# Attention with three units per branch instead of four query tiles, turned in 64-row halves

### Which function is being tuned?

```python
def masked_softmax(s, mask):
    p = jax.nn.softmax(jnp.where(mask, s.astype(jnp.float32), NEG_INF), axis=-1)
    return jnp.where(mask, p, 0.0)
...
        s = jnp.einsum('bthd,btkd->bthk', _rows(q, t0), ks) * scale
        mask = (sel <= qpos[None, :, None])[:, :, None, :]
        p = masked_softmax(s, mask).astype(vs.dtype)
        return jnp.einsum('bthk,btkd->bthd', p, vs)
...
        s = jnp.einsum('btkgd,btksd->btkgs', qr, ks) * scale
        p = masked_softmax(s, m_sel).astype(vs.dtype)
        o_slc = jnp.einsum('btkgs,btksd->btkgd', p, vs)
...
        s = jnp.einsum('btkgd,bskd->btkgs', qr, kw) * scale
        p = masked_softmax(s, m_win).astype(vw.dtype)
        o_win = jnp.einsum('btkgs,bskd->btkgd', p, vw)
```

### Which lines change?

A branch becomes three units: the query tile with 256 keys, the one with 512, and the ones with 128 and 384 side by side in one bank. The steps fall from 48 to 36, and the counts that semaphores carry on from are lowered to match (left out below). Each turn is done in two halves of 64 query rows, and each of the two PSUM banks takes the same half of both heads, so that ScalarE copies one half of both heads and VectorE the other. VectorE copies between its two mask passes, where it copied after both. Turns now wait for both copies of the unit before.

```diff
         QS = [M.f(512) for _ in range(2)]
         M.pos = HT1
         QS.append(M.f(512))
-        sm = M.f(3, 8)
+        sm = M.f(3, 16)
         M.pos = TM1
         Ebuf = [[M.f(512) for _ in range(4)] for _ in range(2)]
-        PTb = [[M.f(512) for _ in range(4)] for _ in range(2)]
+        PTall = M.f(2, 4, 512)
+        PTb = [[PTall[:, h, x, :] for x in range(4)] for h in range(2)]
         assert M.pos == HT1
         OAB = M.size - 8192 - (M.base + 4 * M.size - LINE_AT) % LINE // 4
         assert M.pos <= OAB
...
                 branches.append((4 + r, 1 + 2 * (r // 2) + br_, 4 + r, br_ == 0, br_ == 1, (r // 2, r % 2) if br_ == 0 else None, (1 + br_) * 8 + 2 * r))
         kvcols = [(KA, VA), (KVB + 256, KVB + 384), (KVB + 512, KVB + 640), (KVB + 320, KVB + 448), (KVB + 576, KVB + 704)]
         KVSET = [0, 1, 2, 0, 1]
-        NB = 4 * len(branches)
-        TILES = [0, 3, 1, 2]
+        UNITS = [(1,), (3,), (0, 2)]
+        NU = len(UNITS)
+        NB = NU * len(branches)
         TBK, OBK, PBK = [4, 5], 6, [2, 3] + 11 * [7]
 
-        preps = [("kv", 0, -1), ("q", 0, -1), ("q", 1, 0), ("q", 2, 2), ("q", 3, 5), ("kv", 1, 8), ("q", 4, 10), ("kv", 2, 13), ("q", 5, 18),
-                 ("kv", 3, 22), ("q", 6, 26), ("kv", 4, 30), ("q", 7, 34)]
+        preps = [("kv", 0, -1), ("q", 0, -1), ("q", 1, 0), ("q", 2, 1), ("q", 3, 3), ("kv", 1, 6), ("q", 4, 7), ("kv", 2, 9), ("q", 5, 13),
+                 ("kv", 3, 16), ("q", 6, 19), ("kv", 4, 22), ("q", 7, 25)]
         place = {(k, n): p for p, (k, n, _) in enumerate(preps)}
 
         def starting(i):
...
 
             k, n, _ = preps[p]
             if n >= 3:
-                e.wait_ge(*at("at_s", 8 * (kv_last(n - 3) if k == "kv" else q_last(n - 3)) + 8))
+                e.wait_ge(*at("at_s", 2 * NU * ((kv_last(n - 3) if k == "kv" else q_last(n - 3)) + 1)))
             e.wait_ge(*at("aq_tr", p + 1))
             e.tensor_copy(KS[KVSET[n]] if k == "kv" else QS[n % 3], bank[PBK[p]][:, :]).then_inc(sem("aq_lo"), 1)
 
-        def att_tile(k):
-
-            qt = TILES[k % 4]
-            return k // 4, qt, (qt + 1) * P, k % 4
+        def att_unit(k):
+
+            tiles, w = [], 0
+            for qt in UNITS[k % NU]:
+                tiles.append((qt, w, (qt + 1) * P))
+                w += (qt + 1) * P
+            return k // NU, tiles, w, k % 4
 
         def score_bank(k, h):
             return bank[2 * (k % 2) + h]
 
+        def turned_half(r):
+
+            return bank[TBK[r]][:, :].rearrange("p (h k q) -> p h k q", h=2, k=4)
+
+        def weights_half(r, x, n):
+
+            return PTall[:, :, x, :].rearrange("p h (k q) -> p h k q", k=4)[:, :, 0:n, 64 * r:64 * r + 64]
+
         def att_pv(e, k):
 
-            b, qt, w, x = att_tile(k)
+            b, tiles, _, x = att_unit(k)
             _, kv, pr, first, last, cmp_, _ = branches[b]
             o, c = bank[OBK], kvcols[kv][1]
             e.wait_ge(*at("at_h", k + 1))
             e.wait_ge(*at("at_l", k + 1))
-            if k % 4 == 0 and first:
+            if k % NU == 0 and first:
                 if pr > 0:
                     e.wait_ge(*at("at_ol", pr))
                 if cmp_:
                     e.matmul(o[:, :], BD[:, cmp_[0], cmp_[1], :], PTC[cmp_[0]], start=True, stop=False, skip_group_check=True)
-            for kt in range(qt + 1):
-                for h in range(2):
-                    m = e.matmul(o[64 * h:64 * h + 64, qt * P:qt * P + P], PJ[:, kt, c:c + 64], PTb[h][x][:, kt * P:kt * P + P],
-                                 start=kt == 0 and first and not cmp_, stop=kt == qt and last, skip_group_check=True)
+            for qt, a, _ in tiles:
+                for kt in range(qt + 1):
+                    for h in range(2):
+                        m = e.matmul(o[64 * h:64 * h + 64, qt * P:qt * P + P], PJ[:, kt, c:c + 64], PTb[h][x][:, a + kt * P:a + kt * P + P],
+                                     start=kt == 0 and first and not cmp_, stop=kt == qt and last, skip_group_check=True)
             m.then_inc(sem("at_pv"), 1)
 
         def att_products(i):
 
             k = i - 5
-            if k % 4 == 0:
+            if k % NU == 0:
                 return []
-            return [x for x in ((k - 1, k) if k % 4 == 1 else (k,)) if 0 <= x < NB]
+            return [x for x in ((k - 1, k) if k % NU == 1 else (k,)) if 0 <= x < NB]
 
         def att_outs(i):
 
             k = i - 5
-            return branches[k // 4][2] if 0 <= k < NB and k % 4 == 3 and branches[k // 4][4] else None
+            return branches[k // NU][2] if 0 <= k < NB and k % NU == NU - 1 and branches[k // NU][4] else None
 
         def att_o(pr):
             return (OA if pr < 4 else OB), pr % 4
         def tensor_attention(e):
             for i in range(NB + 5):
                 if i < NB:
-                    b, qt, w, x = att_tile(i)
+                    b, tiles, _, x = att_unit(i)
                     n, kv = branches[b][0:2]
-                    if i % 4 == 0:
+                    if i % NU == 0:
                         e.wait_ge(*at("aq_lo", max(place["q", n], place["kv", kv]) + 1))
                     if i >= 2:
                         e.wait_ge(*at("at_m", 2 * (i - 2) + 2))
-                    parts = [(0, w)] if w == P else [(0, w // 2), (w // 2, w)]
-                    for a, z in parts:
-                        for h in range(2):
-                            r = slice(64 * h, 64 * h + 64)
-                            m = e.matmul(score_bank(i, h)[:, a:z], QS[n % 3][r, qt * P:qt * P + P], KS[KVSET[kv]][r, a:z], start=True, stop=True, skip_group_check=True)
-                            if z == w:
-                                m.then_inc(sem("at_s"), 1)
+                    for qt, c0, w in tiles:
+                        parts = [(0, w)] if w == P else [(0, w // 2), (w // 2, w)]
+                        for a, z in parts:
+                            for h in range(2):
+                                r = slice(64 * h, 64 * h + 64)
+                                m = e.matmul(score_bank(i, h)[:, c0 + a:c0 + z], QS[n % 3][r, qt * P:qt * P + P], KS[KVSET[kv]][r, a:z], start=True, stop=True, skip_group_check=True)
+                                if (qt, c0, w) == tiles[-1] and z == w:
+                                    m.then_inc(sem("at_s"), 1)
                 k = i - 3
                 if 0 <= k < NB:
-                    b, qt, w, x = att_tile(k)
+                    _, _, w, x = att_unit(k)
+                    if k >= 1:
+                        e.wait_ge(*at("at_h", k))
+                        e.wait_ge(*at("at_l", k))
                     for h in range(2):
                         e.wait_ge(*at("at_p", 2 * k + h + 1))
-                        if k >= 1:
-                            e.wait_ge(*at(("at_h", "at_l")[h], k))
-                        for kt in range(qt + 1):
-                            m = e.transpose(bank[TBK[h]][:, kt * P:kt * P + P], Ebuf[h][x][:, kt * P:kt * P + P], ident)
-                        m.then_inc(sem("at_t"), 1)
+                        for n in range(w // P):
+                            for r in range(2):
+                                q = slice(64 * r, 64 * r + 64)
+                                m = e.transpose(turned_half(r)[:, h, n, :], Ebuf[h][x][q, n * P:n * P + P], ident[q, q])
+                                if h == 1 and n == w // P - 1:
+                                    m.then_inc(sem("at_t"), 1)
                 for k in att_products(i):
                     att_pv(e, k)
                 for p in starting(i):
             for i in range(NB + 5):
                 k = i - 3
                 if 0 <= k < NB:
-                    b, qt, w, x = att_tile(k)
+                    _, _, w, x = att_unit(k)
                     e.wait_ge(*at("at_t", 2 * k + 1))
                     if k >= 4:
                         e.wait_ge(*at("at_pv", k - 3))
-                    e.activation(PTb[0][x][:, 0:w], bank[TBK[0]][:, 0:w], ACT.Copy).then_inc(sem("at_h"), 1)
+                    e.activation(weights_half(0, x, w // P), turned_half(0)[:, :, 0:w // P, :], ACT.Copy).then_inc(sem("at_h"), 1)
                 if i < NB:
-                    b, qt, w, x = att_tile(i)
+                    _, tiles, _, x = att_unit(i)
                     for h in range(2):
-                        c = 2 * x + h
...
                     hi_to(e, CH["branch"] + HL)
 
         def vector_attention(e):
+            def lowered(i, h):
+                b, tiles, _, x = att_unit(i)
+                e.wait_ge(*at("at_s", 2 * i + h + 1))
+                if i >= 4 and h == 0:
+                    e.wait_ge(*at("at_t", 2 * (i - 4) + 2))
+                for j, (qt, a, w) in enumerate(tiles):
+                    c = 4 * x + 2 * j + h
+                    mask = DM[:, qt - 1, 0:w] if b < 4 and qt > 0 else Mc[:, 384 - qt * P:512]
+                    m = e.tensor_tensor_reduce(Ebuf[h][x][:, a:a + w], score_bank(i, h)[:, a:a + w], mask, 1.0, 3e38, ALU.add, ALU.min,
```

(54 more changed lines are left out.)

### What did one profiled run look like?

The page is one execution under the profiler, slowest core; times in us unless marked ns, Lnnn a source line. Parts: engine busy times, 40 slices in busy tenths (PEclk is TensorE's granted clock), DMA queues, the critical chain, the costliest instruction groups (busy, mean ns, idle before and its releaser), DMA issues.

```text
span 1929.4 us, 26958 instructions
## 1 busy us (share of the span) xinstructions
PE 1788.3 (93%) x10264; PEld 1413.8 (73%) x10264; DVE 1088.0 (56%) x2053; ACT 805.7 (42%) x1458; POOL 466.1 (24%) x539
## 2 busy tenths in 40 slices
PE   7999999997997772999999999999999999999997
PEld 6888767786554441877788888888876788888886
DVE  4558776565210105777565543487777566643487
ACT  3344476321333334556443222365557352222352
POOL 1019154201222211135100024400134100123401
PEclk9999999997999996999899999999999999999999
DMA  4244300376999995111137853374211238843473
GB/s 163 84 112 132 108 3 2 132 294 227 378 385 397 396 392 186 54 66 45 55 109 263 297 203 99 110 262 137 85 56 45 77 113 287 297 165 98 138 244 104
DMA packets 158375, 327.89 MB, mean 170 GB/s; under 512 B 13856, under 2 KB 94368, under 8 KB 145952
## 3 DMA queue, kind: packets, MB, share of 16 engines
q1 hardware_dynamic: 140240, 293.37, 43.5%
q10 hardware_dynamic: 12880, 24.33, 3.7%
q0 software_dynamic: 5120, 8.40, 1.3%
HBM read 294.59 MB, written 39.85 MB: 173 GB/s over the span
## 4 chain that ended last, share of the span: by engine, by line
PE 74%; DMA 10%; DVE 9%; issue 2%; ACT 2%; POOL 1%; PEld 1%; PEldq 0%; POOLq 0%; ACTq 0%; DVEq 0%; SPq 0%
PE b L626 20%; PE b L628 20%; PE b L627 20%; DMA m<-in_w_gate_up 7%; PE b L2203 3%; DVE m L2947 2%; DMA m<-in_w_down 1%; PE b L1576 1%; PE b L1619 1%; PE b L2775 1%; PE b L2228 1%; PE b L1608 1%; PE b L2743 1%; PE b L2757 1%; DMA m<-in_w_in 1%
## 5 line engine op out<-in xcount | busy, mean ns | idle before, releaser
L626 PE MATMUL b<-m,m 128*128 128x512 f32 (+3 forms) x2016 | 759.9, 377 | 10.7 <-DVE m L799 4.6
L628 PE MATMUL b<-m,m 128*128 128x512 f32 (+3 forms) x2016 | 751.5, 373 | 0.0
L627 PE MATMUL b<-m,m 128*128 128x512 f32 (+3 forms) x2016 | 751.4, 373 | 0.0
L612 DVE TENSOR_TENSOR m<-m,m 128x1024 fp32r<-128x1024 f32 (+2 forms) x254 | 311.0, 1238 | 333.0 <-ACT m L602 331.9
L626 PEld LDWEIGHTS b<-m,m 128*128 128x128 f32 x2016 | 381.6, 189 | 83.4 <-issue 7.9
L602 ACT ACTIVATE m<-m 128x1024 fp32r<-128x1024 f32 (+2 forms) x276 | 280.3, 1026 | 360.1 <-PE b L628 266.7
L628 PEld LDWEIGHTS b<-m,m 128*128 128x128 f32 x2016 | 381.3, 189 | 64.7
L627 PEld LDWEIGHTS b<-m,m 128*128 128x128 f32 x2016 | 381.7, 189 | 62.1
L2203 PE MATMUL b<-m,m 128*64 128x256 f32 x1024 | 125.5, 388 | 29.2 <-DMA m<-in_w_gate_up 27.9
L2302 DVE SCALAR_TENSOR_TENSOR m<-m,m,b 64x256 f32<-64x256 f32 x32 | 15.4, 482 | 216.0 <-ACT m L2287 216.0
L2203 PEld LDWEIGHTS b<-m,m 128*64 128x64 f32 x1024 | 73.2, 138 | 80.1 <-issue 38.3
(11 more groups left out here) (353 smaller groups left out, 2058.4 us busy)
## 6 DMA issues: line engine op xcount, KB each, us to landing
m<-in_w_gate_up SPq DMA_DIRECT2D x64, 1024.0 KB, 30.4
m<-in_w_gu SPq DMA_DIRECT2D x88, 512.0 KB, 4.4
m<-in_w_down SPq DMA_DIRECT2D x70, 512.0 KB, 6.3
m<-in_w_down SPq DMA_DIRECT2D x32, 1024.0 KB, 30.9
m<-in_w_in SPq DMA_DIRECT2D x48, 512.0 KB, 3.7
s_ws<-m SPq DMA_DIRECT2D x40, 512.0 KB, 3.5
m<-s_ws SPq DMA_DIRECT2D x40, 512.0 KB, 4.6
m<-in_w_in SPq DMA_DIRECT2D x20, 448.0 KB, 3.6
```

The source lines that it names most:

```text
L612: e.tensor_tensor(flat(wlo[HX[i]], i), flat(raw[RX[i][0]], i), fr(flat(whi[HX[i]], i)), ALU.subtract).then_inc(sem("w_lo"), 1)
L626: e.matmul(out, xh, yh, start=start, stop=False, skip_group_check=True)
L627: e.matmul(out, xh, yl, start=False, stop=False, skip_group_check=True)
L628: return e.matmul(out, xl, yh, start=False, stop=stop, skip_group_check=True)
```

### How fast was the old version?

| what | before |
|---|---|
| time, median of three runs | 1933.28 us (1930.99 to 1936.1) |
| profiled execution, its own time | 1930.65 us |
| its span | 1929.4 us |
| TensorE busy over the span | 1788.3 us (93%) |
| VectorE, ScalarE, GpSimd busy | 1088.0, 805.7, 466.1 us |
| first and last start of a score matmul (L1608) | 240.1 and 349.2 us |
| last start of a product (L1576) | 360.4 us |

### What was predicted before the run?

TensorE was taken to bound the loop; 5.4 us from fewer group starts and 2 us of idle time, less 0.5 us in the drain, with turns costing about the same, made about 7 us less: 1926 us, range 1916 to 1937.

### Faster or slower?

The edit saved 0.54% of the run time.

The kernel takes 1922.3 us after the change (median of nine runs, 1916.02 to 1925.16) against 1933.28 before; the ratio is 0.9946, with a 95% interval of 0.9933 to 0.9959, so it is faster by about 11 us, or 0.5%. The forecast was 1926 us, 1916 to 1937.

The account below looks back on a forecast made before the run.

Parts of the forecast that it names:

- That TensorE bounds the loop: In the attention loop TensorE is the bound, busy 29.29 of 30 us, so the change pays by TensorE's own time.
- Three group starts less: Per branch, 11 groups of matmuls become 8, saving about 0.45 us, or 5.4 us over twelve branches.
- the idle time gone: TensorE's idle time in the loop, about 0.2 us a branch, vanishes for the most part: 2 us more.
- The half turns: Turns double to 40 per branch at 0.05 to 0.06 us each, costing 2.16 us as before or a little more.
- four records of score matmuls: Source of the half-turn estimate: four half-height score matmuls of 128 columns take 0.42 us, about 0.065 us each less a start.
- The strongest way to the other side: Half turns don't overlap and cost 0.108 us each: 26 us more over the loop, about 1951 us; slower had 0.18.
- VectorE's earlier copy: VectorE evicts turned weights earlier, which with three larger units' slack removes most of TensorE's idle time, 2 us together.
- The drain at the loop's end: At the loop's end the drain gets somewhat coarser with the change, losing 0.5 us.
- The sum: All terms over the kernel together make about 7 us less, for 1926 us; faster had 0.57.
- the stages behind only start earlier: The stages after the loop start earlier by the whole gain.

### Why was the prediction right, and which of its terms were not?

**Main cause.** The change makes the kernel 11 us faster (1922.3 against 1933.28 us) for two reasons that depend on each other. The attention loop, which TensorE bounds, spends less of TensorE's time on turning the softmax weights. And VectorE's copy of the turned weights moved between its two mask passes, ahead of the output's subtraction, so that TensorE can use that time. Half turns alone, on the four tiles of before and with the copy where it was, made the kernel slower (1937.97 us, ratio 1.0042). The full change with the copy put back behind both passes took 1934.36 us (1.0017), so without the early copy nothing of the gain is left. The full change with whole turns put back took 1926.4 us (0.9979): the half turns are worth 4 us by the medians, 6 by the ratios, and the rest of the gain doesn't need them. Half turns and early copy together on the four tiles took 1925.05 us (0.9951), nearly all of the change's 0.9946. The step from four tiles to three units adds 0.19 us a branch in the traces (8.63 against 8.44 us) and isn't seen in the times. The early copy by itself, with whole turns on four tiles, wasn't run.

**That TensorE bounds the loop: right.** It was busy for 29.29 of 30 us before. With three units, the early copy and whole turns one branch, from 294.77 to 303.32 us, is 8.55 us of matmuls without a stop, and the mean branch took 9.25 us; with half turns it took 8.44. After the change TensorE is busy for 27.50 of 30 us, and waits for the copies and for the output's subtraction stand in the chain beside it.

**Three group starts less and the idle time gone, forecast as 0.45 + 0.2 us a branch: right in the sum, not shown in the parts.** With whole turns, three units and the early copy a branch went from 9.88 to 9.25 us, 0.63 less. But where the units alone were changed, with half turns and the early copy on either side, they gave 0.19 us a branch and not 0.45. How the 0.63 divides with whole turns wasn't run apart.

**The half turns, forecast to cost what the whole ones did (0.05 to 0.06 us each, 2.16 us a branch or a little more): the term that was mis-sized.** Sixteen take 0.49 us and eight 0.25, so 0.031 each, or 1.24 us for the 40 of a branch. Eight whole ones take 1.02 us, 0.108 each beyond a start of 0.15. The forecast had taken a half turn from four records of score matmuls (two float32 matmuls, two records each), which stream 128 columns where a half turn streams 64. When all lower row halves were issued before all upper ones, sixteen took 0.80 us, 0.05 each, just the forecast's figure. So a half of the rows and of the columns brings the turn from 0.108 to 0.05 us; which of the two does it wasn't run apart. Alternating the halves brings it from 0.05 to 0.031; as each half goes to its own PSUM bank, the rows and the banks alternate together, and the runs don't tell them apart. The three groups of a branch, starts and all, fell from 2.68 to 1.48 us; 0.81 us of that shows in the branch (9.25 to 8.44), and the rest went into waits.

The Trainium skill's page "TensorE: Matmul & The Clock Gate", section "LDWEIGHTS (loading the stationary operand)", has the load's time go by its columns, whatever the rows; from its formula I estimate 107 ns for 128 columns and 1.7 us for the loads of sixteen half turns, if they ran one after the other. In the trace they don't: a load record lasts 0.14 us, and sixteen half turns take 0.49 us with their loads. The same page, section "The mechanism", says that loads overlap running matmuls only where the row group differs; 0.49 us with alternating halves against 0.80 us with halves in a row agrees with its direction, though 0.80 us for sixteen such loads leaves some overlap there too.

**The strongest way to the other side, a half turn at a whole turn's 0.108 us and a kernel of 1951 us: didn't happen,** as a half turn took 0.031 us. The real danger was another one that the forecast didn't have: since each of the two PSUM banks now holds one half of both heads, no turn of a unit can start before both engines have copied the unit before. Turning in halves shortens the matmuls and lengthens the wait for the copies. With the copy behind both mask passes VectorE ended it at 293.15 us where ScalarE had ended its own at 291.52, and TensorE stood still for 1.87 us; a wait of 1.27 to 1.87 us came in every branch from 262 to 334 us. The forecast credited VectorE's earlier copy with part of 2 us; with the rest of the change in place it is worth 12 us (1934.36 against 1922.3), some of it through TensorE's granted clock, which was 0.91 from 262 to 334 us with the late copy and 1.00 with the early one.

**The drain at the loop's end, forecast to lose 0.5 us as larger units make it coarser: right in direction, mis-sized.** From the last group of scores to the next stage it went from 12.0 to 17.7 us, so it lost 5.7. VectorE's copy, on which the next turns wait, stands there behind three splits of weight blocks for the stage that follows (3.5 us of VectorE's work, which start 2.3 us late because they wait for ScalarE's). TensorE idled 6.2 us and then ran at a granted clock of 0.50. With the splits moved behind the last copy the drain took 11.1 us and the kernel 1914.62 us. The splits stood at the same place before the change, where TensorE's longest stop was 2.07 us. The half turns aren't what made that place dear: every kernel with three units and the splits there drained in 17.7 to 18.5 us, whole turns or half; on four tiles it was 11.8 us with half turns alone and 15.1 with the early copy too.

**The sum.** Forecast were about 0.62 us a branch and 7 us in all. The traces show 1.44 us a branch (9.88 to 8.44; the 9.36 us that the forecast read was a branch of the shorter of two kinds), 16.9 us up to the last scores (108.7 to 91.8), and 5.7 us given back in the drain. The gain in the loop was more than twice the forecast's, and the loss in the drain over ten times; that the two errors have opposite signs, and the time came out near the forecast, is luck. That the stages behind only start earlier was right: the loop ends 10.6 us sooner in the profile, and the median is 11 us lower.

### What carries over to other kernels?

Where an engine that bounds a loop is made faster, look at once for the engine whose result it must wait for next, and put that result first in that engine's order: here the cheaper matmuls were worth nothing (1937.97 and 1934.36 us against 1933.28) until a copy moved ahead of a pass that nobody waited for so soon. Work for the next stage that is slipped into a loop's last steps stands in front of the copies that the drain lives on; it belongs behind the last of them. Ask of a term taken from a similar instruction whether it streams as many columns and whether its neighbour can run beside it.

### What did the hardware show that was not expected?

- A turn of 64 rows into 64 columns costs 0.031 us when row halves, and with them the PSUM banks, alternate and 0.05 us when they don't; a whole one of 128 by 128 costs 0.108 us.
- A short stop can cost twice. After the 6.2 us stop at the loop's end the granted clock was 0.50, which is the level of 1.2 GHz, and 24 products took 2.59 us instead of 1.46. In the kernel with the late copy, too, after a stop of 1.74 us in the chain between two groups of turns, 24 products took 2.76 us, at a granted clock of 0.73 from 272 to 276 us and 0.84 from 276 to 280. It isn't so after each stop: half turns on four tiles with the late copy stopped TensorE for 1.67 us in the chain, and the granted clock from 240 to 340 us was 1.00.
